# S5 inputs that change layout before the norm, with root and shift put on by VectorE

**Profile.** One profiled execution on the slowest core, in us unless ns is written; L12 is line 12 of the kernel. 1 busy time (PEld: TensorE's weight loads), 2 busy tenths in 40 slices (PEclk: granted clock), 3 DMA queues, 4 the chain that ended last, 5 costly groups with the idle time before them and its releaser, 6 DMA issues.

```text
span 2177.2 us, 25280 instructions
## 1 busy us (share of the span) xinstructions
PE 2095.5 (96%) x9952; PEld 1747.3 (80%) x9952; DVE 1150.2 (53%) x1590; ACT 620.8 (29%) x687; POOL 39.0 (2%) x44
## 2 busy tenths in 40 slices
PE   4999999999999999999999999999979999999998
PEld 3788888789898887888888777778868777888886
DVE  6576554655545446885444665544447644333332
ACT  2222222222323222322222322222231224434222
POOL 2000000000000000000000000000000000000000
PEclk9999999999999999999999999999986999999999
DMA  8456564423223233667454244444657232222231
GB/s 303 158 177 208 168 204 154 157 78 120 82 77 119 76 119 102 225 219 244 151 182 152 83 149 137 143 142 145 246 185 269 82 97 77 96 96 96 92 107 54
DMA packets 245215, 314.18 MB, mean 144 GB/s; under 512 B 31632, under 2 KB 218256, under 8 KB 242848
## 3 DMA queue, kind: packets, MB, share of 16 engines
q1 hardware_dynamic: 204528, 282.66, 39.0%
q10 hardware_dynamic: 40624, 30.68, 4.5%
HBM read 289.97 MB, written 27.53 MB: 146 GB/s over the span
## 4 chain that ended last, share of the span: by engine, by line
PE 58%; issue 34%; DVE 4%; DMA 2%; SPq 1%; POOL 1%; ACT 1%; ACTq 0%; POOLq 0%; DVEq 0%
PE ps L1470 14%; PE ps L1471 14%; PE ps L1472 14%; PE ps L1497 4%; PE ps L1498 4%; PE ps L1501 4%; PE ps L1639 1%; DMA dt<-in_s_log_dt 1%; PE ps L1744 1%; PE ps L1746 1%; PE ps L1731 1%; SPq L413 1%; POOL dt L472 0%; PE ps L1641 0%; DVE rot L1043 0%
## 5 line engine op out<-in xcount | busy, mean ns | idle before, releaser
L811 DVE TENSOR_TENSOR w_lo<-w_raw,w_hi 128x1024 fp32r<-128x1024 f32 x174 | 212.9, 1224 | 450.3 <-ACT w_hi L486 448.9
L486 ACT ACTIVATE w_hi<-w_raw 128x1024 fp32r<-128x1024 f32 x352 | 345.3, 1029 | 350.6 <-PE ps L1472 274.1
L1470 PE MATMUL ps<-h_hi,w_lo 128*128 128x512 f32 x1008 | 397.1, 394 | 3.4 <-DVE w_lo L811 2.0
L1471 PE MATMUL ps<-h_lo,w_hi 128*128 128x512 f32 x1008 | 394.3, 391 | 0.0
L1472 PE MATMUL ps<-h_hi,w_hi 128*128 128x512 f32 x1008 | 394.1, 391 | 0.0
L1470 PE MATMUL ps<-g_hi,w_lo 128*128 128x512 f32 x832 | 324.0, 389 | 0.0
L1472 PE MATMUL ps<-g_hi,w_hi 128*128 128x512 f32 x832 | 323.7, 389 | 0.0
L1471 PE MATMUL ps<-g_lo,w_hi 128*128 128x512 f32 x832 | 323.7, 389 | 0.0
L1497 PE MATMUL ps<-h_hi,w_lo 128*128 128x512 f32 x752 | 299.0, 398 | 9.7 <-ACT h_hi L500 6.7
L1498 PE MATMUL ps<-h_hi,w_hi 128*128 128x512 f32 x752 | 297.1, 395 | 0.0
L1501 PE MATMUL ps<-h_lo,w_hi 128*128 128x512 f32 x752 | 235.0, 394 | 0.0
(11 more groups left out here) (215 smaller groups left out, 1982.9 us busy)
## 6 DMA issues: line engine op xcount, KB each, us to landing
w_raw<-in_ffn_w_in SPq DMA_DIRECT2D x86, 1024.0 KB, 6.8
ada_raw<-in_ada_w SPq DMA_DIRECT2D x128, 512.0 KB, 4.8
w_raw<-in_ffn_w_out SPq DMA_DIRECT2D x32, 1024.0 KB, 5.5
w_raw<-in_ret_w_in SPq DMA_DIRECT2D x24, 1024.0 KB, 5.3
w_raw<-in_ffn_w_out SPq DMA_DIRECT2D x16, 768.0 KB, 4.4
tb<-s_rec SPq DMA_DIRECT2D x6, 2048.0 KB, 8.2
w_raw<-in_ret_w_out SPq DMA_DIRECT2D x8, 1024.0 KB, 5.1
w_raw<-in_s_w_glu SPq DMA_DIRECT2D x8, 1024.0 KB, 5.3
```

The costliest lines, as they stand in the source:

```text
L486: copy = lambda o, i: nc.scalar.activation(o, i, ACT.Copy)
L811: V.tensor_tensor(w_lo[k % 2][:, 0:HALF, :], w_raw[k % 2][:, 0:HALF, :], raw_f32(w_hi[k % 2][:, 0:HALF, :]), ALU.subtract).then_inc(w_lo_h ...
L1470: nc.tensor.matmul(o, wl, xh, start=start, stop=False)
L1471: nc.tensor.matmul(o, wh, xl, start=False, stop=False)
```

**Old kernel.**

| | before |
|---|---|
| median of 3 runs | 2181.3 us (2178.75 to 2181.97) |
| the profiled execution | 2179.02 us, span 2177.2 us |
| PE busy | 2095.5 us, 96% of the span |
| DVE busy | 1150.2 us, 53% |
| ACT busy | 620.8 us, 29% |
| POOL busy | 39.0 us, 2% |
| mean granted PE clock | 0.972 |

**Reference program.**

```python
def rms_norm(x, g):
    y = xf * lax.rsqrt(jnp.mean(xf * xf, axis=-1, keepdims=True) + NORM_EPS)
    return (y * g.astype(jnp.float32)).astype(x.dtype)

def modulate(h, shift, scale):
    return h * (1.0 + scale[:, None, :]) + shift[:, None, :]

def s5_layer(u, a_re, a_im, b_re, b_im, c_re, c_im, d_skip, log_dt, w_glu):
    ...
    ug = uf.reshape(Bsz, L, G, K).astype(jnp.complex64)      # G = 64 groups of K = 16 channels
    bu = jnp.einsum('blgk,gpk->blgp', ug, B_bar)
    _, states = lax.associative_scan(combine, (a, bu), axis=1)
    y = jnp.einsum('gkp,blgp->blgk', C_mat, states).real.reshape(Bsz, L, Dm)
    y = jax.nn.gelu(y + d_skip.astype(f32) * uf).astype(u.dtype)
    y1, y2 = jnp.split(y @ w_glu, 2, axis=-1)
    return y1 * jax.nn.sigmoid(y2)

# layer 1, its middle part
h = modulate(rms_norm(x, norm_g[i, 1]), sh2, sc2)
m = s5_layer(h, ...)
x = x + g2[:, None, :] * m
```

**Patch.** While FFN 2 gives out its tiles, ScalarE multiplies each by the scale of its channels, in `s_buf` (`u_tile`), and the tile goes through DRAM to the S5 layout without root and shift. For the layout of S5 the shift is one number for each partition, group and block, and the root is one number for each partition and chunk of tokens; both are brought there by one matmul each with masks (`hop_to`, new input `s5_masks`). Once the roots are known, VectorE multiplies the tile `us` by them and adds the shift, in place, a block at a time (`us_both`): blocks 0 and 1 ahead of the scans, block b + 2 behind scan b. The split of the second GLU chunk's low part and the clearing of `acc` move behind the first two blocks. TensorE's `states` wait for VectorE instead of for the load. At the first GLU pair ScalarE makes the high part of the next weight chunk ahead of the sigmoid and no more behind it.

```diff
--- before.py
+++ after.py
@@ -175,7 +175,6 @@
...
         tb += [sb(f"tb{2 + k}", [P, REC], F32, g_at + k * HB) for k in range(4)]
         tables = [*tb, tb[2], tb[3]]
-        u = sb("u", [P, KT, L], F32, g_at + 4 * HB)
         rot, tur, scanned, decays = (sb(n, [P, L], F32, g_at + 5 * HB + 4 * L * k)
                                      for k, n in enumerate(("rot", "tur", "scanned", "decays")))
...
@@ -186,6 +185,12 @@
...
         ys = sb("ys", [P, GB, SC + 1, SK], F32, right)
         yt = sb("yt", [P, GB, SC + 1, SK], F32, right + 4 * GB * (SC + 1) * SK)
+        hop_at = right + 8 * GB * (SC + 1) * SK
+        spread, spread_in = sb("spread", [P, NC], F32, hop_at), sb("spread_in", [P, NC], F32, hop_at + 4 * NC)
+        us_shift = sb("us_shift", [P, GB, KT], F32, hop_at + 8 * NC)
+        s5_masks = sb("s5_masks", [P, SK + GB], F32, hop_at + 12 * NC)
+        k_mask, g_mask = s5_masks[:, 0:SK], s5_masks[:, SK:SK + GB]
+        hop_to = sb("hop_to", [P, 2, SC, SK], F32, right + 4 * D)
         s_prev = [sb(f"s_prev{r}", [P, L], F32, right + 4 * L * r) for r in range(2)]
         decay, sin, cos = (sb(n, [P, L], F32, right + 4 * L * k) for k, n in enumerate(("decay", "sin", "cos")))
...
@@ -492,22 +501,12 @@
...
                 copy(w_hi[k % 2][:, HALF:r, :], w_raw[k % 2][:, HALF:r, :]).then_inc(w_hi_done, 1)
 
-            def norm(k, shift, plain=None):
+            def norm(k, shift):
 
                 for t in range(KT):
                     act.wait_ge(xn_done, 1 + KT * k + t + 1)
-                    if plain is None:
-                        nc.scalar.activation(h_hi[:, t], slots[t % 4], ACT.Identity,
-                                             bias=mods[:, shift + t:shift + t + 1]).then_inc(h_hi_done, 1)
-                    elif plain == "u":
-                        nc.scalar.activation(u[:, t].rearrange("p (j c) -> p c j", j=SC),
-                                             slots[t % 4].rearrange("p (c j) -> p c j", j=SC), ACT.Identity,
-                                             bias=mods[:, shift + t:shift + t + 1],
-                                             scale=scale1[:, t:t + 1]).then_inc(hf_done, 1)
-                        if t:
-                            u_store(k, t - 1)
-                        if t >= 4:
-                            us_load(t - 4)
+                    nc.scalar.activation(h_hi[:, t], slots[t % 4], ACT.Identity,
+                                         bias=mods[:, shift + t:shift + t + 1]).then_inc(h_hi_done, 1)
 
             def final_gain(t):
...
@@ -528,12 +527,19 @@
...
                                          scale=rstd[:, t:t + 1]).then_inc(scaled_act, 1)
 
-            def u_store(k, t):
-                act.wait_ge(hf_done, HF[k] + t + 1)
+            def u_tile(t):
+                if t >= 2:
+                    act.wait_ge(u_out[t - 2], 16)
+                nc.scalar.activation(s_buf[:, t % 2].rearrange("p (j c) -> p c j", j=SC),
+                                     x_sb[:, t].rearrange("p (c j) -> p c j", j=SC), ACT.Identity,
+                                     scale=scale1[:, t:t + 1]).then_inc(hf_done, 1)
+                act.wait_ge(hf_done, HF[4] + t + 1)
                 act.dma_start(u_dram[t].rearrange("j p c -> p j c"),
-                              u[:, t].rearrange("p (j c) -> p j c", j=SC)).then_inc(u_out[t], 16)
+                              s_buf[:, t % 2].rearrange("p (j c) -> p j c", j=SC)).then_inc(u_out[t], 16)
 
             def us_load(t):
+                if t == CSIL_TILE:
+                    act.wait_ge(mods_done, MODS_NEED[5])
                 act.wait_ge(u_out[t], 16)
                 act.dma_start(us[:, t], u_dram[t].rearrange("j (k g) c -> (j k) (g c)", g=GB)).then_inc(us_in[t], 16)
...
@@ -564,7 +570,7 @@
...
                     then(tile + 1)
 
-            def out_phase(n0, chunks, pair0, final=False, begun=False, then=None):
+            def out_phase(n0, chunks, pair0, final=False, begun=False, then=None, hop=False):
                 m = len(chunks)
                 def body(j, begun=False):
...
@@ -577,7 +583,15 @@
...
                                 for t in range(2):
                                     final_copy(j * 4 + 2 * dp - 2 + t)
+                            if hop and c == 1 and j * 2 + dp:
+                                for t in range(2):
+                                    us_load(j * 4 + 2 * dp - 2 + t)
                         square(j * 2 + (pair0 + dp), j * 4 + 2 * dp, final_gain if final else None)
+                        if hop:
+                            if j * 2 + dp == 0:
+                                act.wait_ge(scale_u, 1)
+                            for t in range(2):
+                                u_tile(j * 4 + 2 * dp + t)
                 if final or begun or then:
                     for j in range(2):
...
@@ -639,7 +653,7 @@
...
                     nc.scalar.activation(csil[:], csil[:], ACT.Silu).then_inc(csil_done, 1)
                 out_phase(n0 + 2 * FFN_PAIRS, FFN_OUT, OUT_PAIRS * (SUB[f] + 1), last,
-                          then=first_tables if f == 2 else None)
+                          then=first_tables if f == 2 else None, hop=f == 2)
 
             def win_copy(b):
...
@@ -723,8 +737,7 @@
...
             def s5():
                 A = nc.scalar.activation
-                u_store(4, KT - 1)
-                for t in range(KT - 4, KT):
+                for t in range(KT - 2, KT):
                     us_load(t)
 
...
@@ -748,10 +761,13 @@
...
                     if dp:
                         split_hi(n + 1, 1)
+                    if dp == 0:
+                        split_hi(n + 2, 0)
                     act.wait_ge(w_used, n + 2)
                     act.wait_ge(x_done, dp + (5 * OUT_PAIRS + 1))
                     A(s_buf[:], ps[:, GLU_GATE[dp % 2]], ACT.Sigmoid).then_inc(gate_done, 1)
-                    split_hi(n + 2, 0)
+                    if dp:
+                        split_hi(n + 2, 0)
                     square(dp + 5 * OUT_PAIRS, dp * 2)
 
...
@@ -837,36 +852,74 @@
...
                 dve.sem_inc(acc_done, 1)
 
-            def norm(k, l, s, kind="h"):
-                dve.wait_ge(mods_done, MODS_NEED[k])
+            def set_scale(l, s, need):
+                dve.wait_ge(mods_done, need)
                 c = (l * N_MOD + 3 * s + 1) * KT
                 g = COL_G + (3 * l + s) * KT
                 st(V.scalar_tensor_tensor(out=scale1[:], in0=mods[:, c:c + KT], scalar=1.0, in1=par[:, g:g + KT],
                                           op0=ALU.add, op1=ALU.mult))
+
+            def norm(k, l, s):
+                set_scale(l, s, MODS_NEED[k])
                 mean_square(k)
                 st(V.memset(acc[:], 0.0))
-                if kind == "u":
-                    split_lo(C_GLU + 1, 1)
                 dve.wait_ge(rbc_done, k + 1)
 
...
                 for t in range(KT):
                     if t >= 2:
-                        if kind == "h":
-                            norm_lo(k, t - 2, shift)
+                        norm_lo(k, t - 2, shift)
                     if t >= 4:
-                        if kind == "h":
-                            dve.wait_ge(h_lo_done, HK[k] * KT + t - 3)
-                        else:
-                            dve.wait_ge(hf_done, HF[k] + t - 3)
-                    if kind == "h":
-                        norm_mult(t)
-                    else:
-                        V.tensor_tensor(slots[t % 4], x_sb[:, t], ps[:, 5], ALU.mult).then_inc(xn_done, 1)
-                if kind == "h":
-                    norm_lo(k, KT - 2, shift)
-                    norm_lo(k, KT - 1, shift)
+                        dve.wait_ge(h_lo_done, HK[k] * KT + t - 3)
+                    norm_mult(t)
+                norm_lo(k, KT - 2, shift)
+                norm_lo(k, KT - 1, shift)
+
+            def begin_hop():
+                set_scale(1, 1, MODS_NEED[4])
+                c = (N_MOD + 3) * KT
+                dve.wait_ge(masks_in, 16)
+                shape = [P, GB, KT]
+                st(V.tensor_tensor(spread[:].rearrange("p (g b) -> p g b", b=KT),
+                                   mods[:, c:c + KT].unsqueeze(1).broadcast_to(shape),
+                                   g_mask.unsqueeze(2).broadcast_to(shape), ALU.mult))
+                st.wait()
+                dve.sem_inc(scale_u, 1)
+
+            def us_mult(b):
+                v = us[:, b].rearrange("p (g c) -> p g c", c=NC)
+                dve.wait_ge(us_in[b], 16)
+                V.tensor_tensor(v, v, spread[:].unsqueeze(1).broadcast_to([P, GB, NC]), ALU.mult).then_inc(us_scaled, 1)
+                return v
+
+            def us_both(b):
+                v = us_mult(b)
+                dve.wait_ge(us_scaled, b + 1)
+                V.tensor_tensor(v, v, us_shift[:, :, b].unsqueeze(2).broadcast_to([P, GB, NC]),
+                                ALU.add).then_inc(us_dve, 1)
+
+            def us_norm(k):
```

(51 more changed lines are left out.)

**After the run.** The edit hardly moved the run time (-0.46%).

| | before | after |
|---|---|---|
| median | 2181.3 us (5 runs, 2178.75 to 2182.89) | 2171.62 us (5 runs, 2169.38 to 2172.41) |
| ratio | | 0.9954, 95% interval 0.994 to 0.9969 |
| the profiled execution | 2179.02 us, span 2177.2 us | 2169.38 us, span 2167.6 us |
| PE busy | 2095.5 us | 2092.4 us |
| DVE busy | 1150.2 us | 1161.3 us |

The kernel is 9.7 us faster. TensorE does the same matmuls, but for the few that spread the roots over the partitions; VectorE is busy 11 us longer, and that costs less than the change saves.

What follows compares the result with a forecast made beforehand. TensorE was taken as starved by a chain of waits from GpSimd's root through two DRAM transfers to the first S5 matmul. 9.5 - 2.9 + 1.1 + 0.5 = 8.2 us off 2181.3 gave 2173 us, range 2167 to 2179.5.

Steps and rivals of the forecast that it cites:

- The first matmul 10 us earlier: Root ahead of S5 to first S5 matmul: without the DRAM transfers between them, it starts at about 1621 instead of 1630.99.
- The first scan 9.5 us earlier: Start of S5's scans: gains 9.5 us, less than the matmul, since the weight split and a second block now precede it.
- At the lower clock the pairs (product and sum on a block) fit into VectorE's gaps: S5 scans up to about 1671.8: TensorE at its lower clock sets the pace, so the new pairs fit into VectorE's gaps.
- At the higher clock two pairs cost 1.45 us each: S5 scans after about 1671.8: VectorE sets the pace; two of six pairs fall there, costing 2.9 us in sum.
- Half a microsecond back behind the last scan: Behind the last S5 scan: some of TensorE's slack may return, a gain of 0.5 us.
- The split ahead of the sigmoid, 1.1 us: First GLU pair: the 1.03 us split ahead of the sigmoid starts the second GLU pair some 1.1 us sooner.
- The sum: Whole kernel: 9.5 - 2.9 + 1.1 + 0.5 = 8.2 us gained.
- The strongest way to a slower kernel: FFN 2 output and S5: late weight splits and TensorE mostly at 1.2 GHz give 2186 us; slower overall had 0.06.

**Why the prediction was right.**

**The main cause.** The kernel got faster because the store and the load that bring a tile into the layout of S5 were taken out from between the last residual of FFN 2 and the first S5 matmul and put beside FFN 2's matmuls, where they cost nothing that shows. It is shown by the run with only this undone, all eight tiles stored and loaded behind the last residual, with root and shift still by VectorE: it took 2179.42 us, no different from the kernel before in the same series, 2180.18 us (ratio 0.9992, interval 0.9982 to 1.0002), while the changed kernel takes 2171.62 us. FFN 2 itself got no longer: from the root of the norm ahead of it to the root ahead of S5 it was 408.6 us before and after. Counted from the start of the last residual, the first S5 matmul came after 18.27 us before, 16.76 us with late transfers, 12.74 us with late transfers and no table or weights loaded beside them, and 7.43 us in the changed kernel. So 5.3 us of the gain are the copies, the store and the load that stand behind the residual when the transfers are late, and 4.0 us are what they lose to the table of 2 MB and the weights that are issued at the same moment. Only 1.5 us are left for taking root, product and bias out from ahead of the transfers, and this is a net figure: the first store started 7.0 us earlier (2.5 us behind the residual's start, not 9.5), and 4.0 us of that went into a store of 9.17 us beside the table, where the kernel before needed 5.16. With the table held back the same step was worth 5.5 us at the first matmul (18.27 to 12.74), though the whole stage was then no shorter than before (181.80 us root to root against 181.52). The DMA page of the Trainium skill (DMA: Bandwidth & Descriptors, section on queues, rings and completion order) says that each DMA engine takes turns between the queues it has work for, a packet at a time; that agrees with the first store, 9.2 us beside the table and at most 5.1 us without it.

**The first matmul 10 us earlier.** From the root it was 15.41 us and became 4.56 us, 10.85 us less. The size was right, and partly by luck, as two errors inside nearly cancel: the prediction took over the root's 2.4 us of the kernel before, and it took 1.01 us; it put the product on block 0 at 0.69 us, and it took 1.59. The long product is one on which GpSimd works at the same time: the seven products beside GpSimd (the first one, and the six behind a scan) took 1.59 us, and the one on block 1, with GpSimd idle, took 0.69 us. With late transfers, where GpSimd was done before it began, the product on block 0 took 0.69 us too. The sums took 0.69 us, but none of them ran beside GpSimd, so they show nothing about it. The Trainium skill, GPSIMD Engine Reference, section Specifications, says that GpSimd and VectorE share SBUF interfaces and contend when VectorE reads two inputs from SBUF. The traces agree: 0.69 against 1.59 us for the same product.

**The first scan 9.5 us earlier.** It was 19.20 us behind the root and is 8.67: 10.5 us. The weight split and a second block do stand ahead of it, as was said. Putting the weight split and the clearing of `acc` back between root and block 0 made the first scan 1.6 us later, so their new place is part of the gain.

**At the lower clock the pairs (product and sum on a block) fit into VectorE's gaps.** This held, and it is the step that a busy share of 9.4 in 10 would have argued against. The lead at the first scan was 10.5 us and at the fifth still 10.4 us (59.70 against 49.27). With the pairs on blocks 2 to 5 left out the fifth scan was no earlier (50.36 us; 49.27, 50.12 and 50.18 us in three executions with them): VectorE then waited up to 4.1 us for TensorE, which runs at 1.2 GHz there and sets the pace.

**At the higher clock two pairs cost 1.45 us each.** They cost 1.33 us each: scan to scan went from 8.88 to 10.21 us. With the pairs on the last two blocks left out the way from the fifth to the last scan was 26.63 us instead of 29.29. That is less than the 2.28 us that a pair lasts, since the making of a GLU input's low part, which stood right behind a scan, no longer meets GpSimd: it takes 0.69 us now and took 1.59, the meeting having passed to the product.

**Half a microsecond back behind the last scan.** The prediction let some of TensorE's slack there return as 0.5 us of gain. This step missed: 1.5 us were lost. The last scan was 7.8 us earlier than before, the last block's matmuls only 6.3 us (94.33 us behind the root before, 88.03 after), because TensorE was at 0.52 of its clock from 1690 to 1700 us and still had a GLU product to finish. In the window ahead of this low stretch TensorE was busy 8.3 us of 10. Without the last two pairs a low stretch came too, 0.66 in 1700 to 1710 us; what sets its moment is not shown.

**The split ahead of the sigmoid, 1.1 us.** TensorE's idle time ahead of the second GLU pair fell from 2.05 to 1.18 us, so 0.87 us. With only this order undone it was 2.05 us again.

**The sum.** 8.2 us were forecast. The stage gave 8.36 us, root to root, and the medians differ by 9.7 us (ratio 0.9954, interval 0.994 to 0.9969). The terms add up differently: 10.5 at the first scan, less 2.7 for the two pairs, less 1.5 for the low clock behind the scans, plus 0.9 for the split, is 7.2 us. The remaining 1.2 us may be in the main a second low stretch that the kernel before had behind its longer GLU gap (0.83 of the clock in 1720 to 1730 us, 1.00 after). The longer gap alone doesn't bring it: with the sigmoid first again the clock stayed at 1.00. So this last microsecond is not shown to be the change's, and that the total came so close to 8.2 us is partly luck.

**The strongest way to a slower kernel** that the prediction named was late weight splits in FFN 2 and S5 mostly at the lower clock. Neither came. TensorE was busy in all of 1540 to 1610 us after as before, at a clock of 1.00, though the DMA share reached 1.07 in one of these windows and ScalarE's work there rose to 5.4 us of 10. The clock rose at about 1660 us of the span (0.50 in the windows up to 1650, 0.52 in 1650 to 1660, 1.00 in 1660 to 1690), where before it rose at about 1672.

**What to carry to other kernels.**

A layout change through DRAM that stands behind a norm can be started ahead of it, if the norm is a factor for each token and can be put on in the new layout; here that was worth the first tile's copy, store and load, plus what they lost to loads that start at the same moment (5.3 and 4.0 us at the first matmul). Whether added work on an almost full engine costs anything is read from who waits for whom, and changes with the clock of the other engine. For effects of one microsecond compare between two marks inside the trace, since the whole run carries shifts of 1 to 2 us from elsewhere.

**What the runs showed of the hardware.**

- A product of two SBUF operands, 128x512, took 0.69 us on VectorE alone and 1.59 us with GpSimd at work; operations of 64x512 with one operand in PSUM, at the start of the second scan of the kernel before and beside GpSimd, kept their 0.69 us. It goes the other way too: GpSimd's product of 128x512 took 1.67 us and not 1.05 where a weight split of VectorE had begun before it.
- TensorE stayed at its lower clock (0.50, 0.50 and 0.52) from 1630 to 1660 us although it was busy for the whole of every window; its clock fell again at 1690, behind a window in which it was busy 8.3 us of 10.
- GpSimd's root of 128x4 took 1.01 us in every norm behind the first but one; the 2.40 us in the kernel before, beside a weight split of VectorE, did not return when the split was put back and began 0.65 us behind the root's start. The cause is open.
